# First phase of a decoder layer: h from scale alone for six token tiles, shift added afterwards

## The edit

`h_values` is divided between VectorE (first four blocks) and ScalarE (last four) in the first phase. Scale's weights are loaded into `h_f`, shift's into free places, so no load waits for a buffer. Tiles 0 to 5 get a shift of zero (`mod_col[:, 0]` set to 0); tiles 6 and 7 wait for shift. Afterwards shift is added to `h_hi + h_lo` of tiles 0 to 5, which are split anew in 16 pieces (`again`), and shift's product with the value weights, one row, is added to `vn` of these tiles. The value weights are split in four parts instead of two.

```diff
+UNSHIFTED = 6
...
+        def again(n):
+            return n % KT, slice(0, HALF) if n < KT else slice(HALF, UNSHIFTED * P)
# loads (SyncE)
-            for chunk in range(2):
-                for k in range(KT):
-                    ada_load(chunk * KT + k, chunk, k)
             x_load(0)
+            for k in range(KT):
+                sp.dma_start(h_f[:, 0, k], w_ada[1, k]).then_inc(s_scale_in[k], 16)
             x_load(1)
-            for part, s in zip(vw_half, s_rawv):
+            for part, s in zip(vw_part, s_rawv):
                 sp.dma_start(raw_v[:, part], w_v[:, part]).then_inc(s, 16)
-            for t in range(2, TT):
+            x_load(2)
+            x_load(3)
+            for k in range(KT):
+                sp.dma_start(shift_early[k], w_ada[0, k]).then_inc(s_shift_in[k], 16)
+            for t in range(4, TT):
                 x_load(t)
# TensorE
-            for t in range(2):
-                turn_x(t)
-            pe.wait_ge(s_vw_lo[0], 1)
+            turn_x(0)
+            pe.wait_ge(s_ada_used, KT)
+            modulation(1, 5)
+            turn_x(1)
             pe.wait_ge(s_mod, 2)
-            for t in range(2, TT):
-                turn_x(t)
-                token_major(t - 2)
-            token_major(TT - 2)
-            token_major(TT - 1)
+            for t in range(TT):
+                token_major(t)
+                if t + 2 < TT:
+                    turn_x(t + 2)
+                if t + 3 == TT:
+                    pe.wait_ge(s_ada_used, 2 * KT)
+                    modulation(0, 6)
+            pe.wait_ge(s_shift_wide, 1)
+            for k in range(KT):
+                mm = pe.matmul(ps[:, 7, 0:VN], shift_wide[:, k], raw_v[:, k * VN:(k + 1) * VN], start=k == 0,
+                               stop=k == KT - 1)
+            mm.then_inc(s_value_row, 1)
...
+                if T == T_IDX:
+                    pe.wait_ge(s_again, KT * (half + 1))
# ScalarE
+            for t in range(TT):
+                act.wait_ge(s_mod, 4 if t >= UNSHIFTED else 2)
+                h_values(t, 2 * (t % 2) + 1, 0)
+                h_hi_part(2 * t)
+                h_hi_part(2 * t + 1)
+                if t == 0:
+                    vw_hi_part(2)
+                    vw_hi_part(3)
+                    x_root(2)
+                if t + 3 < TT:
+                    x_root(t + 3)
+                if t >= 2:
+                    v_out(t - 2)
+            split_hi(0)
+            for n in range(2 * KT):
+                k, c = again(n)
+                act.wait_ge(s_v, UNSHIFTED)
+                act.wait_ge(s_again_sum, n + 1)
+                act.activation(h_hi[:, k, c], h_again[n % 2][:, 0:c.stop - c.start], ACT.Copy).then_inc(s_again_hi, 1)
             v_out(TT - 2)
             v_out(TT - 1)
# GpSimd
             for t in range(TT):
                 h_lo_part(2 * t)
                 h_lo_part(2 * t + 1)
-                if t == 2:
-                    split_lo(0)
+                if t == 0:
+                    for i in (2, 3):
+                        part = vw_part[i]
+                        pool.wait_ge(s_vw_hi, i + 1)
+                        pool.tensor_tensor(vw_lo_flat[:, part], raw_v[:, part], vw_hi_flat[:, part].bitcast(F32),
+                                           ALU.subtract).then_inc(s_vw_lo[1], 1)
+            split_lo(0)
+            for n in range(2 * KT):
+                k, c = again(n)
+                pool.wait_ge(s_again_hi, n + 1)
+                pool.tensor_tensor(h_lo[:, k, c], h_again[n % 2][:, 0:c.stop - c.start], h_hi[:, k, c].bitcast(F32),
+                                   ALU.subtract).then_inc(s_again, 1)
# VectorE
+            for k in range(KT):
+                scale_sum(k)
+                if k == 2:
+                    normed_x(0)
+            normed_x(1)
+            for i in range(2):
...
+                dve.tensor_tensor(vw_lo_flat[:, part], raw_v[:, part], vw_hi_flat[:, part].bitcast(F32),
+                                  ALU.subtract).then_inc(s_vw_lo[0], 1)
...
+            for t in range(UNSHIFTED):
                 h_values(t, 0)
                 if t + 2 < TT:
                     normed_x(t + 2)
+                for k in range(shift_done, min(KT, 2 * t)):
+                    shift_sum(k)
+                shift_done = min(KT, 2 * t)
+            dve.wait_ge(s_mod, 3)
...
+            dve.tensor_tensor(mod_col[:, 0, :], ps[:, 6, 0:KT], bias_col[0], ALU.add).then_inc(s_mod, 1)
+            dve.wait_ge(s_mod, 4)
+            for t in range(UNSHIFTED, TT):
+                h_values(t, 0)
+            dve.tensor_copy(shift_wide, mod_col[:, 0, :].unsqueeze(2).broadcast_to((P, KT, P))).then_inc(s_shift_wide, 1)
+            dve.wait_ge(s_h, 2 * UNSHIFTED)
+            for n in range(2 * KT):
+                k, c = again(n)
+                if n >= 2:
+                    dve.wait_ge(s_again, n - 1)
+                dve.scalar_tensor_tensor(h_again[n % 2][:, 0:c.stop - c.start], h_hi[:, k, c].bitcast(F32),
+                                         mod_col[:, 0, k:k + 1], h_lo[:, k, c].bitcast(F32), ALU.add,
+                                         ALU.add).then_inc(s_again_sum, 1)
             dve.wait_ge(s_vn, TT)
+            dve.wait_ge(s_value_row, 1)
+            for t in range(UNSHIFTED):
+                dve.tensor_tensor(vn[:, t], ps[:, 7, 0:VN], vn[:, t], ALU.add).then_inc(s_values, 1)
```

More of the change, by code:

```diff
@@ L195, in build @@
         raw_v = region_b[:, TT * VN:TT * VN + KT * VN]
+        shift_early = [w_f[:, k * D:(k + 1) * D] for k in range(5)] + [raw[:, 0, 0:D], raw[:, 1, 0:D],
+                                                                        region_b[:, 2 * D:3 * D]]
         ada_raw = [region_b[:, i * D:(i + 1) * D] for i in range(3)]
@@ L201, in build @@
         forget = ada_sum1
+        shift_wide = region_c[:, 0:L].rearrange("p (k n) -> p k n", k=KT)
+        h_again = [region_c[:, L + i * HALF:L + (i + 1) * HALF] for i in range(2)]
         y_s = region_c[:, :].rearrange("p (c n) -> p c n", c=BT)
@@ L218, in build @@
         vw_hi, vw_lo = (v.rearrange("p (k n) -> p k n", k=KT) for v in (vw_hi_flat, vw_lo_flat))
-        vw_half = [slice(i * KT // 2 * VN, (i + 1) * KT // 2 * VN) for i in range(2)]
+        vw_part = [slice(2 * i * VN, 2 * (i + 1) * VN) for i in range(4)]
         ys = [vw[:, i * L:(i + 1) * L] for i in range(8)]
@@ L312, in build @@
         s_raw = [sem("s_raw0"), sem("s_raw1")]
-        s_rawv = [sem("s_rawv0"), sem("s_rawv1")]
+        s_rawv = [sem(f"s_rawv{i}") for i in range(4)]
+        s_scale_in = [sem(f"s_scale_in{k}") for k in range(KT)]
+        s_shift_in = [sem(f"s_shift_in{k}") for k in range(KT)]
+        s_shift_wide = sem("s_shift_wide")
+        s_value_row = sem("s_value_row")
+        s_values = sem("s_values")
+        s_again_sum = sem("s_again_sum")
+        s_again_hi = sem("s_again_hi")
+        s_again = sem("s_again")
         s_w_hi = sem("s_w_hi")
@@ L489, in ada_load @@
                 if n >= 3:
-                    sp.wait_ge(s_ada_used, n - 2)
+                    sp.wait_ge(s_ada_used, 2 * KT + n - 2)
                 src = w_ada[chunk, k] if k < KT else rows[chunk // 3:chunk // 3 + 1, :].partition_broadcast(P)
@@ L501, in x_load @@
                 sp.dma_start(xs[:, t], x[t * P:(t + 1) * P, :]).then_inc(s_xt[t], 16)
-            for chunk in range(2):
-                for k in range(KT):
-                    ada_load(chunk * KT + k, chunk, k)
             x_load(0)
+            for k in range(KT):
+                sp.dma_start(h_f[:, 0, k], w_ada[1, k]).then_inc(s_scale_in[k], 16)
             x_load(1)
-            for part, s in zip(vw_half, s_rawv):
+            for part, s in zip(vw_part, s_rawv):
                 sp.dma_start(raw_v[:, part], w_v[:, part]).then_inc(s, 16)
-            for t in range(2, TT):
+            x_load(2)
[3 more added lines that the diff above has]
+            for t in range(4, TT):
                 x_load(t)
+            sp.wait_ge(s_ada_used, 2 * KT - 1)
             for T in range(T_AFS):
@@ L552, in _ @@
                 for late in range(ADA_CUT[k], ADA_CUT[k + 1]):
-                    ada_load(2 * KT + late, *ADA_LATE[late])
+                    ada_load(late, *ADA_LATE[late])
                 T = T_GD + 2 + k
@@ L558, in _ @@
                 tile_load(T, w_o[T - T_WO])
-            sp.wait_ge(s_mod, 4)
+            sp.wait_ge(s_mod, 6)
             sp.wait_ge(s_g_row, 2)
@@ L631, in turn_x @@
                 if t >= 2:
-                    pe.wait_ge(s_hval, 2 * (t - 1))
+                    pe.wait_ge(s_hval, t - 1)
+                    pe.wait_ge(s_hval_act, t - 1)
                 for k in range(KT):
@@ L646, in _, with modulation @@
             pe.wait_ge(s_pack, 48)
-            for c in range(2):
-                pe.wait_ge(s_ada_used, (c + 1) * KT)
+            def modulation(c, bank):
                 for k in range(KT):
-                    mm = pe.matmul(ps[:, 5, c * KT + k:c * KT + k + 1], ada_sum1[:, c, k * P:(k + 1) * P],
```

(105 more changed lines are left out.)

## What the kernel has to compute

```python
mod = jax.nn.silu(c) @ w_ada[l] + b_ada[l]                 # c: (1, 1024), w_ada: (1024, 6 * 1024)
sh1, sc1, g1, sh2, sc2, g2 = [m[:, None, :] for m in jnp.split(mod, 6, axis=-1)]
h = _rmsnorm(x, norm_g[l, 0]) * (1.0 + sc1) + sh1          # x: (1, 1024, 1024)
z = h @ w_in[l]            # split into conv, sparse, forgetting, window attention and gates
...                        # four mixers on the parts of z, sigmoid gates, projection
x = x + g1 * _rmsnorm(y, norm_g[l, 1])
h = _rmsnorm(x, norm_g[l, 2]) * (1.0 + sc2) + sh2
y = (jax.nn.silu(h @ w_gate[l]) * (h @ w_up[l])) @ w_down[l]
x = x + g2 * _rmsnorm(y, norm_g[l, 3])
```

## The kernel as it stood

| what | before |
|---|---|
| time, median of three | 1763.02 us |
| profiled execution: time, span | 1760.8 us, 1759.0 us |
| TensorE busy | 1672.6 us, 95% of the span |
| VectorE, ScalarE, GpSimd busy | 1044.9, 595.5, 821.6 us |
| TensorE busy in 0 to 50 us, 60 to 140 us | 10.44 us of 50, 80 of 80 |
| granted clock 40 to 50, 50 to 60, after 60 us | 0.87, 0.79, 1.00 |
| ScalarE's 32 scaled and shifted pieces of 128x128 in the second norm (L1336) | 12.0 us in all |
| GpSimd's difference for a weight tile of 1,024 columns (L1500) | 2407 ns each |
| table loads of ScalarE ahead of Exp and Ln (L1181, L1182) | 1.28 us each |
| VectorE's addition from PSUM, 512 columns (L2148) | 686 ns each |

### One profiled run, no edit

The page is one execution under the profiler, slowest core; times in us unless marked ns, Lnnn a source line. Parts: engine busy times, 40 slices in busy tenths (PEclk is TensorE's granted clock), DMA queues, the critical chain, the costliest instruction groups (busy, mean ns, idle before and its releaser), DMA issues.

```text
span 1759.0 us, 22694 instructions
## 1 busy us (share of the span) xinstructions
PE 1672.6 (95%) x8036; PEld 1394.4 (79%) x8036; DVE 1044.9 (59%) x1746; ACT 595.5 (34%) x1054; POOL 821.6 (47%) x537
## 2 busy tenths in 40 slices
PE   2899999999999999989999999999999999999996
PEld 2787878787888888879888788888888888888884
DVE  5714835656999999947577345743453354345438
ACT  1533336264222222246323354323223222322323
POOL 0621130102446565520388423766558556755664
PEclk9999999998999999999999999999999999999998
DMA  8222141010111111240674511121112011201213
GB/s 288 86 60 60 40 110 42 31 36 32 47 58 45 45 45 51 105 102 1 221 271 160 203 61 48 37 72 48 48 48 72 25 63 55 65 30 48 72 69 158
DMA packets 37166, 138.87 MB, mean 79 GB/s; under 512 B 4592, under 2 KB 4592, under 8 KB 37104
## 3 DMA queue, kind: packets, MB, share of 16 engines
q1 hardware_dynamic: 34864, 130.70, 21.7%
q0 software_dynamic: 2240, 7.34, 1.9%
HBM read 118.10 MB, written 13.63 MB: 75 GB/s over the span
## 4 chain that ended last, share of the span: by engine, by line
PE 80%; DVE 8%; DMA 4%; issue 3%; ACT 3%; POOL 2%; SPq 0%; DVEq 0%; POOLq 0%; ACTq 0%
PE ps L612 23%; PE ps L614 23%; PE ps L613 23%; PE ps L811 4%; PE ps L790 2%; DMA region_b<-in_w_ada 2%; DVE y_f L2179 1%; PE ps L716 1%; DVE y_f L2148 1%; PE ps L717 1%; DVE region_a L2133 1%; ACT y_t L1407 1%; PE ps L642 1%; DMA raw<-in_w_ffn 1%; DVE region_a L2206 1%
## 5 line engine op out<-in xcount | busy, mean ns | idle before, releaser
L612 PE MATMUL ps<-h_t,w_t 128*128 128x512 f32 x1112 | 437.4, 393 | 0.6 <-POOL w_t L1500 0.4
L614 PE MATMUL ps<-h_t,w_t 128*128 128x512 f32 x1112 | 433.6, 390 | 0.0
L613 PE MATMUL ps<-h_t,w_t 128*128 128x512 f32 x1112 | 433.5, 390 | 0.0
L612 PEld LDWEIGHTS ps<-h_t,w_t 128*128 128x128 f32 x1112 | 209.4, 188 | 45.2 <-issue 2.4
L614 PEld LDWEIGHTS ps<-h_t,w_t 128*128 128x128 f32 x1112 | 209.2, 188 | 44.1
L613 PEld LDWEIGHTS ps<-h_t,w_t 128*128 128x128 f32 x1112 | 209.4, 188 | 42.9 <-issue 0.7
L1500 POOL TENSOR_TENSOR w_t<-raw,w_t 128x1280 fp32r<-128x1280 f32 (+1 forms) x50 | 141.6, 2832 | 196.0 <-ACT w_t L1097 195.7
L2148 DVE TENSOR_TENSOR y_f<-ps,y_f 128x512 f32<-128x512 f32 x120 | 80.7, 686 | 217.5 <-PE ps L614 217.5
L1649 POOL TENSOR_TENSOR w_t<-raw,w_t 128x512 fp32r<-128x512 f32 x80 | 110.2, 1383 | 144.5 <-ACT w_t L1388 144.4
L1833 DVE MAX8 top<-region_b 128x8 f32<-128x384 f32 (+5 forms) x192 | 157.9, 881 | 17.3 <-issue 16.7
L1836 DVE MATCH_REPLACE8 region_b<-top,region_b 128x384 f32<-128x384 f32 (+5 forms) x192 | 166.1, 876 | 0.0
(11 more groups left out here) (266 smaller groups left out, 3264.6 us busy)
## 6 DMA issues: line engine op xcount, KB each, us to landing
region_b<-in_w_ada SPq DMA_DIRECT2D x48, 512.0 KB, 4.5
raw<-in_w_ffn SPq DMA_DIRECT2D x46, 512.0 KB, 3.7
raw<-in_w_gates SPq DMA_DIRECT2D x32, 640.0 KB, 3.9
region_d<-in_w_ffn SPq DMA_DIRECT2D x20, 512.0 KB, 4.2
raw<-in_w_z SPq DMA_DIRECT2D x18, 512.0 KB, 3.6
region_a<-in_x SPq DMA_DIRECT2D x8, 512.0 KB, 11.6
raw<-in_w_o SPq DMA_DIRECT2D x8, 512.0 KB, 3.6
region_b<-in_x SPq DMA_DIRECT2D x8, 512.0 KB, 6.6
```

What stands on the lines that cost most here:

```text
L612: pe.matmul(o, a_hi, m_hi, start=first, stop=False, skip_group_check=more)
L613: pe.matmul(o, a_hi, m_lo, start=False, stop=False, skip_group_check=more)
L614: return pe.matmul(o, a_lo, m_hi, start=False, stop=last, skip_group_check=more)
```

## Measured

New time over old: 1.0054, so slower.

| | before | after |
|---|---|---|
| time, median (five runs each) | 1762.11 us (1757.39 to 1763.32) | 1770.28 us (1768.74 to 1774.21) |
| profiled execution: span | 1759.0 us | 1766.9 us |
| first value product | 52.72 us | 27.70 us |
| first projection tile | about 97.7 us | 96.33 us |
| second projection tile | about 108.6 us | 114.52 us |

The changed kernel takes 1.0054 times as long (95% interval 1.0033 to 1.0075): slower by 8.2 us. TensorE starts its products 25 us earlier and is 5.9 us late at the second projection tile. (108.6 us for before is the start of the first projection in the earlier trace rows and two halves of 5.46 us, 24 products of 0.2275 us each.)

A forecast was written before the change was run, and what follows sets the result against it. TensorE was taken to bound the kernel; some 20 us won by tile 5 would be given back behind it, starting the second projection tile near 112 us, 3 us later than before: 1766 us, range 1757 to 1775.

The forecast's parts named there:

- the give-back: Between tile 5 and the second projection tile: the some 20 us won are lost again, second tile 3 us later than before.
- the second split: h split again in 16 pieces: GpSimd's differences about 1.45 us each, opening half 0 near 94 us, half 1 near 100.6.
- The head start: Start of the kernel: scale weights landed at 15.6 us, last sum ends at 17, first product starts near 28 us.
- The middle tiles: Tiles 1 to 5: tile 1 at about 37 us, 5.5 us chain per tile against TensorE's 5.83, tile 5 near 60.3.
- The gap at tile 6: Tile 6 needs shift, summed after tile 5, then a whole chain: product 6 near 74 us, product 7 ends near 84.5.
- slow case: On TensorE: both gaps let its clock fall and piece hand-overs add up, to 1776 us; chance of slower 0.30.
- The tail: After all pieces: last two values, six additions (0.62 us each), two table loads (1.28), weight split, eviction; second tile near 112 us.
- The strongest way to slower: Both gaps let TensorE's clock fall and the hand-overs of the pieces add up, to 1776 us; chance of slower 0.30.

## Looking back

### Why the prediction was right, and where its sum fell short

The forecast was 1766 us, 3 us slower, inside 1757 to 1775; measured were 1770.28 us, 8.2 us slower than before. The mechanism was right, the give-back was sized too small.

**Main cause.** The change wins 25 us at the start and pays about 31 us until the second projection tile, because what depends on shift now lies on TensorE's path behind tile 5. Shown by taking it out: with the loads queued and shift applied to all tiles at once, so that nothing needs correction, the kernel took 1750.83 us, 20 us better than the changed one (each against its own runs of before). Not waiting for shift brings the first product 10 us forward (27.70 against 37.66 us), and the time is 20 us worse even so; by the difference, correcting it costs 30. In TensorE's rows of the changed kernel up to the second projection tile, 14.4 us are idle time in six gaps, 6.3 us the product of shift with the value weights (which ran beside the pieces of the second split and which the forecast's sum didn't name), 1.8 us shift's column sums, and by an estimate from the distances of their starts some 6 us are lost to products at half pace, those of the first tile included.

**The head start: right in kind, and its time in part by luck.** The forecast was that queued loads land scale's weights early and that the first product starts near 28 us; it started at 27.70. On the way there the last of scale's sums was to end at 17 us and ended at 20.15: VectorE made the last five back to back, without waiting for a load, after the norm of tile 0. From there to the first product it took 7.6 us instead of the 11 allowed; the two errors cancel. Some 15 of the 25 us need no deferral: with shift included the first product started at 37.66 us against 52.72 before. By the traces about half of these come from weights that load at about 410 GB/s instead of 250 (last sum at 30.0 us against 37.3), the other half from what stood between last sum and first product, the first input tile above all, which before was loaded behind all weights.

**The middle tiles: right but for 2 us.** Tile 1 was to start at about 37 us and did at 36.92; tile 5 was forecast at 60.3 and came at 62.42. Two terms are missing, and they held the product of tile 2 by 1.67 us: the input tile that is loaded behind shift's weights, which ScalarE took at 37.41 us and finished before the values of tile 2, and GpSimd's two differences of tile 2, which took 3.75 us beside VectorE's sums for shift instead of the 2.51 of tile 0. No run parts the two.

**The gap at tile 6: right.** The product of tile 6 was forecast near 74 us, behind shift's column sums and a whole chain of values, copies and differences; it started at 75.07, after 4.89 us of idle TensorE. With tiles 6 and 7 freed from that wait the kernel took 1763.82 us, 7 us less than the changed one, each against its own runs of before.

**The second split: the term that was mis-sized.** The forecast paid 1.45 us for each piece of 512 columns, as if GpSimd alone set the pace, and opened the two halves of the first projection at 94 and 100.6 us. Measured: 96.33 and 105.41. Two pieces take 3.87 us, 1.93 each: VectorE's addition for the next piece runs against GpSimd's difference (1.77 us instead of 0.71), then ScalarE copies, and with two buffers GpSimd idles for 1.36 us in each round. GpSimd's own piece took 1.27 us, less than was paid; by an estimate, 3.87 less the 1.06 us by which the addition was slowed, a round without that collision would take 2.81 us, near the 2.9 forecast. The second term that was put too low is TensorE's clock. The forecast kept the drop of the clock for its slow case, but at 98 to 100 us the granted clock was 0.50, and the first half with the wait behind it took 9.1 us instead of 5.5. Here that cost nothing by itself, since the second half still waited 0.66 us for its last piece. Without the second split the kernel took 1759.7 us: it is worth 11 us.

**The tail: right in kind, and too long.** Values of the last two tiles after all pieces, six additions, table loads and evictions were to hold the second tile until 112 us; it started at 114.52, after 3.33 us of idle time. From the opening of the second half to the second tile 11.4 us were allowed and 9.1 measured: the first of the two table loads ran beside the additions (105.14 to 106.42 us). So about half of the 4.8 us by which the pieces opened the second half too late was covered by luck. Some 1.6 us more went in the second tile's first products, eight of which took 0.43 us instead of 0.23 (granted clock 0.50 from 116 to 118 us). The 5.9 us of delay and these 1.6 are most of the 7.8 us by which the first products behind the projections come later (148.89 against 141.10 us); the spans of the two profiled executions differ by 7.9. Writing the values and additions between the pieces removed this gap (the first running sum of the forgetting attention came 4.9 us sooner on TensorE), but the kernel still took 1768.66 us, too close to the changed one to be told apart; where the rest of it went, in a stretch that the edit doesn't touch, stays open.

**The strongest way to slower** was named as these two, clock and hand-overs, at 1776 us. They both came, at less than half of the 10 us put on them.

### What to carry to other kernels

Take a change apart into what brings the early start and what pays for it: here the loads, queued and in a new order, and the values, divided between two engines, were worth 12 us together, and the deferral that was built on it cost 20. A correction that is put off is paid on the path if its consumer is the very next stage; it needs a stage between them long enough to hide it. Cost a loop of handed-on pieces by its whole round over all engines and buffers, not by its slowest engine, and allow, besides the idle time of a gap on TensorE, for products at half clock behind it (1.6 us in the tail here).

### What the runs showed of the hardware that was not expected

- After the gap of 3.33 us that ended at 114.52 us, the first five products still ran at the full clock (0.23 us apart) and only those from 115.95 to 118.93 us at half (0.43 apart). A gap of the same length need not be followed by this: where tiles 6 and 7 didn't wait for shift, the gap ahead of the second tile was 3.35 us and ended at 108.31 us, and the granted clock stayed at 1.00 up to 116 us, as in this window (stretch, length, busy PE, PEld, DVE, ACT, POOL, granted clock, DMA share, GB/s). Why, no run shows.

```profile
110.00:112.00 2.00, 2.00 (x10) 1.68 (x9) 0.00 (x0) 0.00 (x0) 1.98 (x3) 1.00 0.82 234
```

- VectorE's sum for shift's weights rose from 1.28 us (scale's, with GpSimd idle) to 2.4 us where GpSimd was at work, and GpSimd's differences of tile 2 beside two such sums from 2.51 to 3.75 us. The longer sums cost nothing here: the last ended at 57.6 us, and TensorE took up the column sums at 68.34. The longer differences stood ahead of a product that waited 1.67 us.
- In the kernel before, the second norm on TensorE runs from 1011.2 to 1074.7 us, 63.5 us; in the changed kernel and in all four experiments it takes 65.0 to 65.2, with single products of up to 582 ns against 377. Its instructions are the same. It is the clock again: the idle time ahead of it was 3.00 us before and 3.05 in the changed kernel, but the granted clock stayed at 1.00 from 1011 to 1019 us before, and was 0.50 from 1017 to 1019 us and 0.68 from 1019 to 1021 in the changed kernel. Why the one gap was followed by the lower clock and the other not, no run shows.
- From 28.22 to 33.54 us the first products of the changed kernel (456 columns) start 0.38 us apart, where later ones start 0.21 us apart, although the granted clock from 28 to 32 us reads 1.00. It cost nothing, since tile 1 wasn't ready before 36.92 us.
